# Attention projections issued one per query tile and gates by tanh; row tiles from the fifth on transposed by DMA in the first norm

**Profile.** How to read it: one execution, slowest core, us unless ns; L and a number is a source line. 1 busy time by engine, 2 the same in 40 slices (tenths; PEclk the granted TensorE clock), 3 DMA queues, 4 the chain that set the end, 5 groups by cost and what they waited for, 6 DMA issues and landing times.

```text
span 2088.1 us, 30390 instructions; the slowest of 8 cores (2079.3 to 2088.1 us)
## 1 busy us (share of the span) xinstructions
PE 2010.5 (96%) x11912; PEld 1036.1 (50%) x11912; DVE 840.0 (40%) x1070; ACT 494.0 (24%) x750; POOL 117.6 (6%) x224
## 2 busy tenths in 40 slices
PE   2999999998999889999999999999999999999997
PEld 2896545565666444444444444444444444444443
DVE  1444466534444421111123534444444444444426
ACT  2442366733444421111101310000000000000013
POOL 1000023320000000000000000000000000000000
PEclk8999999999999899999999999999999999999999
DMA  9614333452221354344472844444444444444423
GB/s 227 177 62 76 57 61 62 82 125 48 42 46 28 62 158 85 70 82 72 90 146 56 146 96 81 81 81 72 70 73 74 71 71 71 71 76 81 81 41 161
DMA packets 16410, 178.12 MB, mean 85 GB/s; under 512 B 2320, under 2 KB 2320, under 8 KB 2320
## 3 DMA queue, kind: packets, MB, share of 16 engines
q0 software_dynamic: 11232, 141.56, 38.4%
q1 hardware_dynamic: 5040, 34.62, 4.7%
HBM read 304.10 MB, written 8.39 MB: 150 GB/s over the span
## 4 chain that ended last, share of the span: by engine, by line
PE 94%; DMA 3%; DVE 1%; issue 1%; ACT 0%; POOL 0%; DVEq 0%; ACTq 0%; POOLq 0%; SPq 0%
PE ps L282 52%; PE ps L866 19%; PE ps L541 8%; PE ps L473 5%; PE ps L705 4%; PE ps L890 2%; DMA xt_d<-xw 2%; PE ps L728 1%; PE ps L745 1%; DMA rbt_s<-rbt 1%; PE ps L450 1%; PE ps L597 0%; PE ps L752 0%; PE ps L611 0%; PE ps L608 0%
## 5 line engine op out<-in xcount | busy, mean ns | idle before, releaser
L1366 DVE TENSOR_TENSOR hres<-hres,ps 128x2048 f32<-128x2048 f32 x119 | 272.3, 2288 | 246.6 <-PE ps L866 226.1
L282 PE MATMUL ps<-uT_own,wslot_a 128*128 128x512 bf16 x1536 | 348.6, 382 | 2.6 <-DVE uT_own L1402 1.4
L282 PEld LDWEIGHTS ps<-uT_own,wslot_a 128*128 128x128 bf16 x1536 | 150.3, 98 | 183.9 <-issue 8.1
L282 PE MATMUL ps<-uT_own,wslot_d 128*128 128x512 bf16 x1024 | 230.3, 379 | 0.0
L866 PE MATMUL ps<-wslot_c,hid_a 128*128 128x512 bf16 x896 | 202.5, 379 | 0.0
L866 PE MATMUL ps<-wslot_b,hid_b 128*128 128x512 bf16 x896 | 202.5, 379 | 0.0
L282 PEld LDWEIGHTS ps<-uT_own,wslot_d 128*128 128x128 bf16 x1024 | 100.2, 98 | 120.8
L866 PEld LDWEIGHTS ps<-wslot_c,hid_a 128*128 128x128 bf16 x896 | 87.7, 98 | 105.7
L866 PEld LDWEIGHTS ps<-wslot_b,hid_b 128*128 128x128 bf16 x896 | 87.7, 98 | 105.7
L282 PE MATMUL ps<-uT_own,wslot_c 128*128 128x512 bf16 x576 | 128.6, 379 | 0.0
L1112 ACT ACTIVATE rr_a<-ps 128x512 f32<-128x512 f32 x64 | 38.2, 597 | 380.0 <-PE ps L282 380.0
(11 more groups left out here) (319 smaller groups left out, 2330.6 us busy)
## 6 DMA issues: line engine op xcount, KB each, us to landing
wslot_a<-w_up POOLq DMA_DIRECT2D x8, 2048.0 KB, 24.8
wslot_c<-w_down POOLq DMA_DIRECT2D x8, 2048.0 KB, 16.3
wslot_d<-w_up POOLq DMA_DIRECT2D x8, 2048.0 KB, 24.7
wslot_b<-w_down POOLq DMA_DIRECT2D x8, 2048.0 KB, 16.3
wslot_a<-w_gate POOLq DMA_DIRECT2D x6, 1536.0 KB, 12.0
hres<-xw SPq DMA_DIRECT2D x8, 1024.0 KB, 14.3
wslot_b<-w_gate POOLq DMA_DIRECT2D x5, 1536.0 KB, 12.0
wslot_c<-w_gate POOLq DMA_DIRECT2D x5, 1536.0 KB, 11.8
```

Of the source, the lines that this page charges most:

```text
L282: ins = e.matmul(out, lhsT=lhs[i], rhs=rhs[i], start=i == 0, stop=i == len(lhs) - 1)
L1366: e.tensor_tensor(out=hres[:, t, :], in0=hres[:, t, :], in1=y, op=ALU.add).then_inc(y_d, 1)
```

**Starting point.**

| what | us |
|---|---|
| time, median of 3 (range) | 2090.02 (2089.04 to 2164.43) |
| the profiled execution's own time | 2089.9 |
| its span on the slowest core (core 7) | 2088.1 |
| TensorE busy in the span | 2010.5 (96%) |
| TensorE waiting for the transposed tiles' copies (L473, 3 waits) | 21.3 |
| TensorE waiting for the first bias sum (L728 for `tmpS_a`, one wait) | 4.5 |
| stretch 700 to 760: TensorE busy, granted clock | 46.23 of 60, 0.77 |
| stretch 800 to 900: TensorE busy, granted clock | 100.00 of 100, 1.00 |

**Reference program.**

```python
u = rms_norm(x, norm_mix_w)
z = u @ w_in            # q, f, i, g of HGRN2 | q, k, v of attention | two gates
f = sigmoid(hf); g = lb + (1 - lb) * f
o = hgrn2_scan(silu(hq) * 128**-0.5, 1 - g, hi, log(g))
y_a = rms_norm(o, hg_norm_w) * silu(hg)
y_b = chunk_band_attention(aq, ak, av, rel_bias)   # own chunk of 64 and the 8 before it
gate_a, gate_b = split(sigmoid(gates))
h = x + (gate_a * (y_a @ w_branch_a) + gate_b * (y_b @ w_branch_b)) @ w_out
h = h + relu(rms_norm(h, norm_mlp_w) @ w_up)**2 @ w_down
out = rms_norm(h, norm_final_w)
```

**Change tried.** The row tiles 4 to 15 of the first norm are transposed by a DMA transpose from `xn` into `uT`, issued by SyncE on the queue that also loads the rows; TensorE's transposes and the two copies out of PSUM stay for tiles 0 to 3. The first DMA transpose waits until the weight unit 2 (`w_f`) has landed, and the loads of row tiles 8 to 15 are each issued behind a transpose. In attention 7 chains precede the steps, the steps 0 to 56 have one chain each, and the steps 57 to 62 one gate chain each; the gates are 0.5 (1 + tanh(x/2)), the tanh in the steps and the halves folded into `hgw` and into the copy to `ybT`. The bias table is loaded in eight parts into three buffers, the first one before the recurrence's end. The order of the halves in the attention's weight units follows the new order of the chains.

```diff
-            for i in range(4, 16):
+            for i in range(4, 8):
                 e.wait_ge(n_xn, i - 3)
                 x_tile(e, i)
-            e.wait_ge(p_o, 16)
-            e.wait_ge(p_u, 16)
-            e.wait_ge(l_ya, 16)
-            e.dma_start(out=rbt, in_=rbt_d).then_inc(rbt_in, 16)
+            e.wait_ge(w_in_s[2], 16)
+            for i in range(4, 16):
+                uT, ts = tile_cols(i)
+                e.wait_ge(n_xn, i + 1)
+                e.dma_start_transpose(out=uT[:, :, ts], in_=xn[i % 2]).then_inc(n_t[i % 2], 16)
+                if i + 4 < 16:
+                    x_tile(e, i + 4)
+            for j in range(8):
+                if j == 0:
+                    e.wait_ge(hp_s, 16)
+                elif j == 1:
+                    e.wait_ge(p_o, 16)
+                    e.wait_ge(p_u, 16)
+                elif j >= 3:
+                    e.wait_ge(td_s, 8 * (j - 2))
+                e.dma_start(out=rbt[j % 3], in_=rbt_d[:, 2 * j:2 * j + 2, :]).then_inc(rbt_in[j % 3], 16)
...
             for i in range(3, 16):
-                if i + 1 < 16:
-                    pe_transpose(e, i + 1)
                 pe_values(e, i, 0, 4)
...
-            elif j < 0 and c == 8:
+            elif g == 6:
                 e.wait_ge(d_T, t_before(16))
-            elif j < 0 and c == 9:
+            elif g == 7:
                 e.wait_ge(d_om, 16)
...
-                if j < 6 or (j == 6 and qt < 5):
-                    pe_at_chain(e, j, qt)
-                elif j == 7 and qt in (1, 4):
-                    pe_gate(e, 0, (qt - 1) // 3)
+                if P + 7 < N_AT:
+                    pe_at_chain(e, P + 7)
+                elif P < 63:
+                    pe_gate(e, (P - 57) // 2, (P - 57) % 2)
...
             e.wait_ge(l_ya, 16)
+            e.wait_ge(td_t, 64)
             for i in range(32):
-                for part in range(2 if i == 0 else 0, 4):
-                    if i == 0 and part == 2:
-                        e.wait_ge(td_t, 64)
+                for part in range(2 if i < 3 else 0, 4):
                     pe_gate(e, i, part)
...
+            e.activation(out=(g_b if part else g_a)[g_buf(i)], in_=bk[b], func=AF.Tanh, scale=0.5).then_inc(ga_g, 1)
...
-                if i >= 2:
+                if 2 <= i < 6:
                     e.wait_ge(n_tp, 2 * (i - 1))
+                elif i >= 6:
+                    e.wait_ge(n_t[i % 2], 16 * (i // 2 - 2))
                 e.scalar_tensor_tensor(out=xn[i % 2], in0=xts[i % 4], scalar=rstd0[:, i:i + 1], in1=wmix, op0=ALU.mult,
...
-                e.tensor_tensor(out=g_a[u], in0=g_a[u], in1=bk[b], op=ALU.mult).then_inc(gd_a, 1)
+                e.scalar_tensor_tensor(out=g_a[u], in0=g_a[u], scalar=1.0, in1=bk[b], op0=ALU.add, op1=ALU.mult).then_inc(gd_a, 1)
```

More of the change, by code:

```diff
@@ L88, in build_nc @@
     hgw = L.put("hgw_s", [1], F32)
+    hgwh = L.put("hgwh", [1], F32)
     crep = L.put("crep_s", [16], F32)
@@ L153, in build_nc @@
     Vext = [L.put("Vext_a", [12, 4, 65], BF16)]
-    PT = [L.put("PT_a", [2, 640], BF16)]
+    rbt = [L.put("rbt_a", [2, 384], F32)]
     assert L.off <= top + 16384
     L.off = top + 16384
-    rbt = L.put("rbt_s", [16, 384], F32)
+    PT = [L.put("PT_a", [2, 640], BF16)]
+    rbt += [L.put("rbt_%s" % c, [2, 384], F32) for c in "bc"]
     tmpS = [L.put("tmpS_%s" % c, [2, 384], F32) for c in "ab"]
@@ L160, in build_nc @@
     rcp = L.put("rcp", [4], F32)
-    assert L.off <= top + 49152
+    assert L.off <= top + 32768
     L.off = H_off
@@ L174, in build_nc @@
     g_b = [L.put("g_b_%s" % c, [512], F32) for c in "ab"]
+    g_a.append(L.put("g_a_c", [512], F32, at=top + 32768))
+    g_b.append(L.put("g_b_c", [512], F32, at=top + 32768 + 2048))
     L.off = top3
@@ L204, in slot_of, with at_chain, g_buf, g_count @@
         return (0, 2, 3, 1)[(u - U_MLP) % 4]
[L207 to L217, removed]
+    QK_AT = ((0, 0), (1, 0), (1, 1), (2, 1), (3, 0), (4, 0), (4, 1), (5, 1))
+    V_AT = ((0, 1), (2, 0), (3, 1), (5, 0))
+    def at_chain(g):
+        if g < 6:
+            return (("p", 0, 0), ("p", 0, 2), ("p", 0, 3), ("v", 0, 0), ("v", 0, 1), ("v", 0, 2))[g]
+        j, c = (g - 6) // 8, (g - 6) % 8
+        if j % 2 == 0:
+            return (("v", j // 2, 3), ("p", j, 1), ("p", j, 4), ("v", j // 2, 4), ("p", j + 1, 0), ("v", j // 2, 5),
+                    ("p", j + 1, 2), ("p", j + 1, 3))[c]
+        return (("p", j, 1), ("p", j, 4), ("p", j + 1, 0), ("p", j + 1, 2), ("p", j + 1, 3), ("v", j // 2 + 1, 0),
+                ("v", j // 2 + 1, 1), ("v", j // 2 + 1, 2))[c]
+    N_AT = 64
+    def g_buf(i):
+        return 2 if i == 2 else i % 2
+    def g_count(i, part):
+        if i >= 3:
+            return 4 * i + part + 1
+        return 2 * i + part + 1 if part < 2 else 6 + 2 * i + part - 1
     w_count = []
@@ L247, in build_nc @@
         hd_g, hd_P, hd_k, hd_s, hd_one = sem("hd_g"), sem("hd_P"), sem("hd_k"), sem("hd_s"), sem("hd_one")
+        n_t = [sem("n_t_%s" % c) for c in "ab"]
         (p_q, p_f, p_g, p_tr, p_u, p_A, p_o, p_ms) = [sem("p_" + c) for c in ("q", "f", "g", "tr", "u", "A", "o", "ms")]
@@ L252, in build_nc @@
         l_sb, l_ya = sem("l_sb"), sem("l_ya")
-        rbt_in = sem("rbt_in")
+        rbt_in = [sem("rbt_in_%s" % c) for c in "abc"]
         t_c, t_s, t_o, t_t = [sem("t_" + c) for c in ("c", "s", "o", "t")]
@@ L277, in seg_of, with tile_cols, wait_transposed @@
             return [f[:, s * 2048 + k * 128:s * 2048 + (k + 1) * 128] for k in range(16)]
+        def tile_cols(i):
+            uT, t0 = ublk(i // 4)
+            return uT, slice(t0 + (i % 4) * 128, t0 + (i % 4) * 128 + 128)
+        def wait_transposed(e, i):
+            if i < 4:
+                e.wait_ge(n_ea, i + 1)
+                e.wait_ge(n_ed, i + 1)
+            else:
+                e.wait_ge(n_t[i % 2], 16 * (i // 2 - 1))
         def chain(e, out, lhs, rhs, done):
@@ L291, in sync_program @@
                 e.dma_start(out=dst, in_=src).then_inc(c_dma, 16)
-            for i in range(4, 16):
+            for i in range(4, 8):
                 e.wait_ge(n_xn, i - 3)
                 x_tile(e, i)
-            e.wait_ge(p_o, 16)
-            e.wait_ge(p_u, 16)
-            e.wait_ge(l_ya, 16)
-            e.dma_start(out=rbt, in_=rbt_d).then_inc(rbt_in, 16)
+            e.wait_ge(w_in_s[2], 16)
[14 more added lines that the diff above has]
+                e.dma_start(out=rbt[j % 3], in_=rbt_d[:, 2 * j:2 * j + 2, :]).then_inc(rbt_in[j % 3], 16)
             e.wait_ge(td_t, 64)
-            for t in range(6):
+            for t in (0, 1, 2, 3, 5, 4):
+                if t == 4:
+                    e.wait_ge(gd_m, 3)
                 e.dma_start(out=hres[:, t, :], in_=xw[1024 + t * 128:1152 + t * 128, :]).then_inc(h_in[t], 16)
@@ L340, in wait_unit_used @@
             elif u < U_GT:
-                e.wait_ge(t_c, (11, 27, 32, 43, 59, 64)[u - U_AT])
+                e.wait_ge(t_c, (12, 25, 32, 44, 57, 64)[u - U_AT])
             elif u < U_OUT:
-                e.wait_ge(g_p, 8 * (u - U_GT + 1))
+                e.wait_ge(g_p, 8 * (u - U_GT + 1) if u > U_GT else 10)
             elif u < U_MLP:
@@ L418, in pool_program @@
                 e.memset(PT[P % 2][0:64, :, 576:640], 0.0).then_inc(tp_z, 1)
-                for at, u in ((2, 15), (18, 16), (24, 17), (34, 18), (50, 19), (56, 20)):
+                for at, u in ((6, 15), (19, 16), (26, 17), (38, 18), (51, 19), (58, 20)):
                     if P == at:
@@ L451, in pe_transpose @@
                 ins.then_inc(n_tp, 1)
-        def tile_cols(i):
-            uT, t0 = ublk(i // 4)
-            return uT, slice(t0 + (i % 4) * 128, t0 + (i % 4) * 128 + 128)
         def pe_values(e, i, q0, q1):
@@ L461, in pe_values @@
             if q0 == 0:
-                e.wait_ge(n_ea, i + 1)
-                e.wait_ge(n_ed, i + 1)
+                wait_transposed(e, i)
             for q in range(q0, q1):
@@ L501, in pe_hist_tr @@
             elif m == 1:
-                e.wait_ge(n_ea, 16)
+                e.wait_ge(n_ea, 4)
             bt = bk[3 + 3 * (m % 2)].bitcast(BF16)
@@ L637, in pe_own @@
                 else:
-                    pe_at_chain(e, -1, 3 * (n - 14))
+                    pe_at_chain(e, 3 * (n - 14))
                 if n:
@@ L644, in pe_own @@
                 else:
-                    pe_at_chain(e, -1, 3 * (n - 14) + 1)
+                    pe_at_chain(e, 3 * (n - 14) + 1)
                 if n:
@@ L651, in pe_own, with at_bank, pe_at_chain @@
                 else:
-                    pe_at_chain(e, -1, 3 * (n - 14) + 2)
-            pe_at_chain(e, -1, 6)
+                    pe_at_chain(e, 3 * (n - 14) + 2)
             pe_o(e, 15)
-            pe_at_chain(e, -1, 7)
+            pe_at_chain(e, 6)
             pe_ms(e, 15)
[L657 to L662, removed]
+        def at_bank(g):
+            return bk[g % 3] if g < 6 else bk[6 + g % 2]
         def wait_at_drained(e, g):
[L666 to L677, removed]
```

(151 more changed lines are left out.)

**Estimate beforehand.** TensorE, busy for 96% of the span, was taken as the bound. Savings of 5 (first norm), 19 and 6 us (attention) sum to 30, a little more for the clock: 2090 - 32 = 2058 us, range 2045 to 2085.

**After the run.** Change in run time: -1.4%.

The kernel after takes 2059.19 us (median of 4 executions, 2058.46 to 2060.56) against 2089.32 us for the kernel before in the same session (2089.04 to 2090.02): a ratio of 0.9856, with a 95% interval of 0.9837 to 0.9875. That is 30 us less. Executions in which one die has a lower granted clock and takes longer are left out of every time here (2164.43 us was one of the kernel before).

What follows compares the result with a forecast made beforehand.

Steps and rivals of the forecast that it cites:

- the forecast 2%: Whole kernel: a time within 2% of the kernel before, given a chance of 0.79.
- the steps without a chain: Last eleven steps of attention: 39.6 us would become 16.4 us when filled, with some 4 us of tail kept; about 19 us saved.
- the first norm: First norm: twelve tiles lose TensorE transposes worth 10.7 us, of which about 5 us are kept as gain.
- the start of attention: First two steps of attention: about 8 us of wait and lower clock go, some 2 come back; 6 us saved.
- the clock: A little more gain where the clock no longer falls, taking the sum from 30 to 32 us.
- the strongest way to a slower kernel: First norm: DMA transpose with row load takes 14 us per tile instead of 7; 84 us lost, 2149 us; slower 0.07.

**Why the prediction was right, and which terms were not.**

The time was forecast at 2058 us, for a measured 2059.19 us; the kernel became 1.4% faster, within the forecast 2%. The largest term, the steps without a chain, was right in its mechanism and its size. That the sum came so close is partly luck, since the errors of the other terms nearly cancel: the first norm was put 4.1 us too low, the start of attention 3.7 us and the clock 2 us too high.

**The main cause: steps of attention without a chain.** A step that has no projection or gate chain to fill it leaves TensorE waiting, and the change gives each of the 64 steps but the last a chain. The forecast took 39.6 us for the last eleven steps, which had two chains, less 16.4 us for the same steps when filled (0.86 us beside the chain in each of the eleven, and the two chains that stood there anyway), less a tail of 4 us that stays, so 19 us saved. Measured, 18.0 us: steps 53 to 62 grew by 9.7 us while eight chains worth 27.7 us moved into them from ahead of and behind attention. The run that put the six gate chains behind the last step shows the cause: steps 57 to 62 then took 2.65 us each in place of 4.31 us with a chain of 3.45 us, so 1.8 us more beside the chain, and with the tail and the gates 11.2 us were lost. The steps 53 to 56 had no run of their own; from before to after they grew from 10.66 to 17.22 us with four chains of 3.46 us, again 1.8 us saved in each.

TensorE waits in an unfilled step for VectorE and ScalarE (1.09 us for the divided output of one step), and its scores take 0.72 in place of 0.45 us. The clock is part of it: with the gate chains behind the last step the granted clock was 0.50 of full speed in the unfilled steps from 704 to 718 us. In the kernel before it was 0.77 from 690 to 720 us on core 7, and two chains took 5.86 and 5.02 us in place of 3.62, which is 3.6 of the 18 us; in the kernel after it was 1.00 there on the same core. How the rest divides between waiting and the clock stays open, since no run separates them.

**The first norm.** The forecast kept 5 of the 10.7 us of TensorE's transposes, for fear that load and DMA transpose together would not fit into the 6.99 us of values of a tile. Measured, 9.1 us on the mean of the cores; with the transposes put back on TensorE the stage took 114.19 us as before against 105.14 us, and the kernel 10 us more. Load and transpose took 6.1 to 6.3 us per tile on SyncE's queue of the slowest core from the third pair on, which fits. The missing 1.6 us are the tiles 4 and 5: the first transpose waits for the weight unit that lands near 72 us (it is issued at 6.4 us, where the forecast had 5.5), and the first two pairs on the queue took 7.7 and 7.5 us. TensorE waited 1.1 and 1.5 us for these tiles on core 7, and 0 to 2.6 us, 1.5 on the mean, over the cores. The gain is not the same in every execution: two other profiles with the same first norm show 105.6 and 107.9 us for it. That the fear was not idle is seen where ten tiles were transposed twice: 9.53 us per tile on the queue, and the stage 19.0 us longer. This is the strongest way to a slower kernel that the forecast named, at 14 us per tile; with load and transpose at 6.1 to 6.3 us it did not come about.

**The start of attention.** The forecast gave 6 us: 8 us of wait and low clock gone, 2 us given back to a wait of the first chain for the recurrence's last norm. Measured, 2.3 us on the mean of the cores. Two filled steps take 2 x 4.31 = 8.6 us; on the mean the first two took 5.6 us more than that before, and not 8, and 3.3 us more after, and not 2. So two sizes were wrong. The gain was read from one core, where the wait for the first bias sum, behind the load of the table, was 4.5 us; over the cores of the same profile it was 1.7 to 4.5 us, and steps 0 and 1 took 11.5 to 16.5 us. And the new wait was sized right (2.24 us), but not what hangs on it: the chain behind it took 5.30 us in place of 3.62, at a granted clock of 0.68. Giving that chain another bank did not help: the first two steps took 12.3 against 11.9 us, because the second scores then waited 1.7 us for the first bias sum, and the next chain took 5.3 us instead.

**The clock.** Two more us were forecast from a clock that no longer falls. None can be told apart: the stretch behind the last step lost 13.8 us, as much as the four gate chains that left it, and its first branch product (eight matmuls) still took 3.57 us on the slowest core, as before, since the last step keeps its tail.

**What only moved.** Eleven chains ahead of the steps became seven, and four gate chains left the stretch behind them (two of the six stood in the steps before): 13.9 and 13.8 us less there, which is no gain by itself. What counts is how little they cost where they went.

**What differs without the change.** The first matmul that needs the fourth of the first row loads began between 55.2 and 66.5 us on the cores of these profiles, in kernels that all issue these loads alike. In three of the six profiles the slowest core is the one where this matmul began last, so the spans of two slowest cores can differ by some us with no cause in the change; the first norm was therefore measured from a mark behind them, and on all cores.

**What to carry to other kernels.**

Spread filler work so that no step of a latency chain is left without some; when such work is moved, count its whole time out of the place that it leaves and into the steps that it fills, and the difference is the gain. A term for a start or an end should be read from all cores, not from the slowest alone, and a wait should be priced with what follows: here 2.2 us of idle time made the next chain 1.7 us longer. A DMA transpose can take work off TensorE if load and transpose together stay under TensorE's time per tile on the queue; look at the issue times in that queue's timeline, and not only at the time to landing.

**What the runs showed of the hardware.**

- A DMA transpose of 512 KB lands about as late as a row load of 1024 KB on the same queue: 6.3 to 9.6 us against 6.2 to 7.8 (medians by buffer, slowest core). The Trainium skill ("DMA: Bandwidth & Descriptors", section "Latency and other measured facts") states 261 GB/s for DMA transposes with a non-contiguous middle dimension, an estimate of 2.0 us for 512 KB; no row here shows a transpose alone. In the run with second transposes, those had no load right ahead of them and landed in a median of 4.4 to 4.7 us, their start and end included. By the share of the DMA engines' time that the queue of loads and transposes took in the first 180 us (44.1%, before 20.6%), each of the 12 transposes took some 3.5 us of all 16 engines, an estimate, so none here is seen to be as fast as the Trainium skill's figure would have it.
- The transposes' packets are small: 25072 more packets under 512 B for 12 tiles, 2089 for each tile of 512 KB, so 251 B on the mean, where the row loads left the count of such packets at 2320 before.
- VectorE's subtraction from the bias table took 1.45 us once on each core, at the start of attention while GpSimd's product `yaT` (1.27 us) ran beside it, and 0.41 us in the median of its other runs. In the kernel before, where it came behind that product, it took 0.42 us at the same place. That the two hinder each other is an inference from this one place.
- The first norm varied from one execution to another with the DMA transposes: 105.1 us on the mean of the cores after, 105.6 us in the kernel that differs only in its last steps of attention and 107.9 us in the one that differs only at the start of attention; with the transposes on TensorE it was 114.1 to 114.3 us on each core.
